# A LayerNorm's channel sums: pre-added over four chunks on GpSimd, two matmuls with ones in place of eight

## What was changed

ScalarE writes only the four squares, in fp32, to the scratch rows `Fp[0..3]`. GpSimd adds chunks pairwise in fp32, three adds for the values and three for the squares, and the last add of each writes bf16 to `hB`. TensorE sums each of the two over the 128 partitions with one matmul. What follows is as before.

```diff
     def ln_copies():
+
+        def add(out, a, b, reads, writes):
+            P.pool(lambda e: e.tensor_tensor(out=out, in0=a, in1=b, op=ALU.add), reads=reads, writes=writes)
+        f = [Fp[i][:, 0:T] for i in range(6)]
         for c in range(4):
-            P.act(lambda e, c=c: e.activation(out=hB[:, c, :], in_=acc[:, c, :], func=AF.Copy),
-                  reads=[("acc", c)], writes=B_KEYS)
-            P.act(lambda e, c=c: e.activation(out=hB[:, 4 + c, :], in_=acc[:, c, :], func=AF.Square),
-                  reads=[("acc", c)], writes=B_KEYS)
+            P.act(lambda e, c=c: e.activation(out=f[c], in_=acc[:, c, :], func=AF.Square),
+                  reads=[("acc", c)], writes=[kF(c)])
+        for c in (0, 2):
+            add(f[4 + c // 2], acc[:, c, :], acc[:, c + 1, :], [("acc", c), ("acc", c + 1)], [kF(4 + c // 2)])
+            add(f[c], f[c], f[c + 1], [kF(c), kF(c + 1)], [kF(c)])
+        add(hB[:, 0, :], f[4], f[5], [kF(4), kF(5)], B_KEYS)
+        add(hB[:, 1, :], f[0], f[2], [kF(0), kF(2)], B_KEYS)
 
     def ln_rest():
-        b1 = next_bank()
-        for c in range(4):
-            mm(psb[b1][:], ones[:], hB[:, c, :], c == 0, c == 3, ["ones"] + B_KEYS, b1)
-        b2 = next_bank()
-        for c in range(4):
-            mm(psb[b2][:], ones[:], hB[:, 4 + c, :], c == 0, c == 3, ["ones"] + B_KEYS, b2)
+        b1, b2 = next_bank(), next_bank()
+        mm(psb[b1][:], ones[:], hB[:, 0, :], True, True, ["ones"] + B_KEYS, b1)
+        mm(psb[b2][:], ones[:], hB[:, 1, :], True, True, ["ones"] + B_KEYS, b2)
```

## The program it belongs to

```python
def layernorm(x, g, b):
    mu = jnp.mean(xf, axis=-1, keepdims=True)
    var = jnp.mean(jnp.square(xf - mu), axis=-1, keepdims=True)
    return (xf - mu) * lax.rsqrt(var + EPS) * g + b

def mixer_c(a, g, w_dw, b_dw, ln_g, ln_b):
    h = a * jax.nn.sigmoid(g)
    h = causal_depthwise_conv(h, w_dw) + b_dw     # width 31
    h = layernorm(h, ln_g, ln_b)
    return jax.nn.silu(h)
```

## Where the time went without the edit

| | |
|---|---|
| three runs, us | 2725.39, 2909.41, 2972.86 |
| the profiled execution, us | 2724.2 |
| its span on the slowest core, us | 2722.7 |
| spans of the 8 cores, us | 2707.1 to 2722.7 |
| TensorE matmul busy | 2613.2 us, 96% |
| VectorE busy | 1570.8 us, 58% |
| ScalarE busy | 717.5 us, 26% |
| GpSimd busy | 281.9 us, 10% |
| share of TensorE in the chain that ended last | 84% |

### Profiler output for the unedited kernel

One profiled execution on the slowest core, in us unless ns is written; L12 is line 12 of the kernel. 1 busy time (PEld: TensorE's weight loads), 2 busy tenths in 40 slices (PEclk: granted clock), 3 DMA queues, 4 the chain that ended last, 5 costly groups with the idle time before them and its releaser, 6 DMA issues.

```text
span 2722.7 us, 38706 instructions; the slowest of 8 cores (2707.1 to 2722.7 us)
## 1 busy us (share of the span) xinstructions
PE 2613.2 (96%) x13106; PEld 1241.7 (46%) x13106; DVE 1570.8 (58%) x2362; ACT 717.5 (26%) x1243; POOL 281.9 (10%) x516
## 2 busy tenths in 40 slices
PE   6999889998999999999999999999999999999997
PEld 3584534443444444444444444444444444444443
DVE  5422595771647736586447846387365855479621
ACT  4521113221233231322213222222213222131221
POOL 3101002111011010100101001011001001010000
PEclk9999999998999999999999999999999999999999
DMA  9396889999569865674647446475555646474442
GB/s 199 65 196 148 178 208 200 194 204 235 191 181 217 237 187 196 181 215 167 199 161 232 162 148 217 160 219 174 174 183 192 201 156 208 156 199 139 150 172 87
DMA packets 151728, 496.06 MB, mean 182 GB/s; under 512 B 85200, under 2 KB 85712, under 8 KB 108400
## 3 DMA queue, kind: packets, MB, share of 16 engines
q1 hardware_dynamic: 134544, 393.27, 44.0%
q0 software_dynamic: 16992, 100.33, 20.8%
HBM read 494.26 MB, written 63.96 MB: 205 GB/s over the span
## 4 chain that ended last, share of the span: by engine, by line
PE 84%; DMA 8%; issue 3%; DVE 2%; ACT 1%; POOL 1%; DVEq 0%; SPq 0%; POOLq 0%; ACTq 0%
PE ps L372 84%; DMA sb_wr<-w_units 5%; DMA kept<-sb_wr 2%; DVE sb_acc L911 1%; PE ps L455 1%; DMA sb_wr<-kept 1%; POOL sb_rsd L416 0%; DVE sb_hnt L438 0%; DVE sb_h L777 0%; DMA sb_hA<-sb_hnt 0%; ACT sb_hnt L430 0%; DVE sb_Fall L953 0%; POOL sb_rsd L414 0%; DMA sb_h<-x 0%; DVE sb_Fall L996 0%
## 5 line engine op out<-in xcount | busy, mean ns | idle before, releaser
L372 PE MATMUL ps<-sb_hA,sb_wr 128*128 128x512 bf16 (+1 forms) x4480 | 872.4, 357 | 12.2 <-DMA sb_wr<-w_units 7.8
L372 PE MATMUL ps<-sb_hB,sb_wr 128*128 128x512 bf16 (+2 forms) x3232 | 705.0, 380 | 22.7 <-DMA sb_wr<-w_units 9.8
L911 DVE SCALAR_TENSOR_TENSOR sb_acc<-sb_hc,sb_cw,sb_acc 128x512 f32<-128x512 bf16 x960 | 663.7, 744 | 0.0
L372 PE MATMUL ps<-sb_wr,sb_actT 128*128 128x512 bf16 (+1 forms) x2876 | 637.0, 381 | 9.1 <-DVE sb_actT L804 5.1
L372 PEld LDWEIGHTS ps<-sb_hA,sb_wr 128*128 128x128 bf16 x4480 | 438.2, 98 | 439.8 <-issue 16.2
L372 PEld LDWEIGHTS ps<-sb_hB,sb_wr 128*128 128x128 bf16 x3232 | 314.7, 98 | 406.2 <-issue 42.7
L777 DVE TENSOR_TENSOR sb_h<-ps,sb_h 128x512 f32<-128x512 f32 (+1 forms) x260 | 166.9, 685 | 521.1 <-PE ps L372 520.9
L804 DVE TENSOR_TENSOR sb_actT<-ps,sb_Fall 128x512 bf16<-128x512 f32 (+2 forms) x376 | 246.8, 657 | 364.1 <-PE ps L372 325.5
L802 ACT ACTIVATE sb_Fall<-ps 128x512 f32<-128x512 f32 (+2 forms) x376 | 214.2, 571 | 919.1 <-PE ps L372 652.1
L372 PEld LDWEIGHTS ps<-sb_wr,sb_actT 128*128 128x128 bf16 (+1 forms) x2876 | 279.2, 98 | 355.3 <-issue 29.9
L430 ACT ACTIVATE sb_hnt<-sb_h 128x1024 bf16<-128x1024 f32 x161 | 168.8, 1050 | 368.1 <-DVE sb_h L777 353.6
(11 more groups left out here) (94 smaller groups left out, 929.6 us busy)
## 6 DMA issues: line engine op xcount, KB each, us to landing
sb_wr<-kept SPq DMA_DIRECT2D x232, 1024.0 KB, 6.3
sb_wr<-w_units POOLq DMA_DIRECT2D x67, 1024.0 KB, 17.7
sb_wr<-kept SPq DMA_DIRECT2D x50, 896.0 KB, 5.1
kept<-sb_wr SPq DMA_DIRECT2D x38, 1024.0 KB, 14.6
sb_g<-grow SPq DMA_DIRECT2D x38, 512.0 KB, 9.1
sb_h<-x SPq DMA_DIRECT2D x33, 512.0 KB, 10.7
out<-sb_h POOLq DMA_DIRECT2D x32, 512.0 KB, 4.2
sb_wr<-w_units POOLq DMA_DIRECT2D x14, 896.0 KB, 17.2
```

The lines of the kernel that those rows point to most:

```text
L372: P.pe(lambda e: e.matmul(out, lhsT, rhs, start=start, stop=stop), reads=reads, writes=[("ps", bank)])
L911: P.dve(lambda e: e.scalar_tensor_tensor(out=at, in0=src, scalar=col, in1=at, op0=ALU.mult, op1=ALU.add), reads=[("hc", c), "cw", ("acc", ...
```

## Timing with the edit

The edit hardly moved the run time (-0.23%).

The kernel takes 2720.16 us (median of 22 runs), 2726.80 us before (median of 22). The ratio is 0.9977, 95% interval 0.9971 to 0.9983: 6.3 us less (1.6 us either way), within 2%.

The account below looks back on a forecast made before the run. TensorE was taken to bound the kernel where the change acts. Savings of 7 x 1.3 + 0.6, about 10 us, from 2725.39 us gave 2715 us, between 2702 and 2731 us.

Parts of the forecast that it names:

- one matmul with ones costs 0.216 us: Middle tile's norm on TensorE: each matmul with ones worth about 0.216 us, six removed worth 1.3 us a tile.
- nothing behind it hides the saving: Behind the sums little is given back: TensorE can come 1.3 us sooner in a middle tile.
- ScalarE's four writes fewer save nothing: In the norm, the four copies leaving ScalarE save nothing, because nothing waits for ScalarE there.
- the normalised values still come in time in a middle tile: Middle tile: last part finished at 1445.6 us, read at 1449.0 us, so still there for TensorE coming 1.3 us sooner.
- the last tile gives half: Last tile: only half of a tile's gain was counted, 0.6 us in the sum.
- the adds stay hidden: GpSimd's adds cost nothing up to about 3.5 us each in a middle tile, some 2.3 us in the last.
- the 1 to 2 us that had been estimated: GpSimd: estimated time of each 128x512 add, for which no row of its own size existed.
- room for up to 3.5 us an add: Middle tile: about five adds must fit between near 1410 us and 1428 us, free up to about 3.5 us each.
- The feared case: GpSimd adds of about 5 us make the matmuls with ones wait some 6 us per tile: about 2765 us; no separate chance.
- 1.3 us in eight tiles: Six matmuls fewer on TensorE save 1.3 us a tile, about 10 us over eight tiles.
- the 9.7 us of the sum: Whole kernel's predicted saving: 7 x 1.3 + 0.6, given as about 10 us.

## Looking back

### Why the prediction was right, and where its sum was too large

**The main cause: TensorE's time in the middle and late tiles.** The kernel became 6.3 us faster because TensorE, which hardly stops there (6.0 us of waits from 1130 to 2500 us on the slowest core before, 3.4 us after), has six matmuls fewer per tile. From the third tile's norm to the end every core is faster, by 7.0 us in the mean (1603.0 to 1596.0 us), and the profiles say why: the stretch of matmuls with ones went from 1.73 to 0.44 us in each of five tiles, the third to the seventh, 6.45 us, and the last tile gave 0.64 us, 7.1 us together. With the eight matmuls cut to two alone, without any add, the whole kernel gained the same 6.3 us (2 to 10) and the part behind the third norm 6.6 us. With 48 matmuls with ones more in the fourth and fifth tile the kernel took 10.6 us more (7 to 15), where 48 times 0.216 us are 10.4.

**Step by step.** The prediction was 2715 us, 10 us less, between 2702 and 2731 us. The range also holds a kernel that gains nothing, so that the measured 2720.2 us lies in it says little; the steps say more. That one matmul with ones costs 0.216 us and that nothing behind it hides the saving: right in the middle tiles, as above. That ScalarE's four writes fewer save nothing: borne out, since the gain came with all eight of its writes in place. That the normalised values still come in time in a middle tile: right, 2.1 us ahead of their reader. That the last tile gives half: right, 0.64 us of 1.29, because the chain from the sums to the normalised values ends the wait there, and the wait grew from 2.74 to 3.39 us on the core where both were read.

**That the adds stay hidden:** right in the middle tiles, but for 0.1 us each. One took 1.27 us, inside the 1 to 2 us that had been estimated; the only row then was an add of one column, 0.27 us, and nothing led from it to this size, so that hit was luck. The step did not hang on it, since the prediction had room for up to 3.5 us an add. The last add ended 12.5 us before its sum was read, 4.1 us in the last tile. With the six adds beside all eight matmuls the kernel took 1.9 us more (0.8 less to 4.4 more), and 0.1 us more from one tile to the next. The feared case, adds of 5 us that hold the matmuls with ones up, did not come.

**The term that was too large** is "1.3 us in eight tiles", about 10 us against 6.3 (4.7 to 7.9) measured. The first two tiles were counted in full, 2.6 us. In the profiled runs the mean time to the third norm hardly moved (1112.9 to 1112.5 us), and the whole measured gain is less than the 7.0 us of the later part. Two things were overlooked there. TensorE waits for first loads of weights in these tiles (19.3 us from 400 to 1130 us on the slowest core before), so its time alone does not pace them, and what is saved there comes back as waiting: up to 1130 us TensorE waited 77.2 us before in the mean of the cores and 79.0 us after, and 79.6 us with the cut to two matmuls alone, where no add is in the way. In kernels whose first tiles were left as they were it was 76.7 and 76.8 us. With 48 matmuls with ones more in the first two tiles, 10.4 us of TensorE's time, the cores took 7.0 us more in the mean (5.6 to 8.4), and 10.4 us more (9.1 to 11.7) with the same 48 in two middle tiles. And GpSimd issues those loads in its own program order, so adds can stand in front of them: on one core a load went out 3.2 us late, judged by the distance between the loads before. That this order can cost time is shown: with 24 adds in the first tile alone the kernel took 29 us more, five loads left together behind them, and TensorE waited 16.93 us for the first on one core, while with the same 24 adds in the fourth tile it took 1.6 us more, from 1.9 less to 5.2 more. The prediction had checked only whether the sums themselves would be late, not what GpSimd's list holds behind the adds.

**What stays open** is how much of the missing 3 us the adds took. With the cut to two matmuls alone the cores gained 7.3 us in the mean (5.6 to 9.0), so 2.4 us of the 9.7 us of the sum were missing without any add. With the six adds beside all eight matmuls the cores took 1.1 us more in the mean (0.0 to 2.3), of which 0.1 us in each middle tile is shown. That the small delay of the loads in the change itself costs anything is argued from the large one, not shown.

### What to carry to other kernels

A saving on the engine that sets the pace counts in full only in the tiles where that engine hardly ever waits: cut the run at a mark that every tile has, and count tiles by stage instead of all of them. Before work is moved to an idle engine, read that engine's list behind the place where it goes: an engine with 10% of busy time may issue loads that somebody waits for, and the cost of moved work is then not its own time but the delay of what stands behind it. Where few us are at stake, look at a stretch on which the cores agree: behind the third norm they lay within 4 us before and 2 us after, ahead of it within 14 and 22 us. The mean of the cores, and TensorE's waits summed over a stage, told what the time of the slowest core could not.

### What was not expected of the hardware

GpSimd's adds slow VectorE's taps where they overlap. GpSimd's and VectorE's timelines of the kernel after, core 7:

```profile
1338.40 1.28 POOL L976 TENSOR_TENSOR sb_Fall<-sb_acc 128x512 f32<-128x512 f32 x1
```

```profile
1337.76 3.15 DVE L911 SCALAR_TENSOR_TENSOR sb_acc<-sb_hc,sb_cw,sb_acc 128x512 f32<-128x512 bf16 x3
...
1341.43 2.06 DVE L911 SCALAR_TENSOR_TENSOR sb_acc<-sb_hc,sb_cw,sb_acc 128x512 f32<-128x512 bf16 x3
```

Three taps took 3.15 us with an add among them and 2.06 us without: 1.1 us longer, most of the add's 1.28 us. The page's busy time of all taps rose from 663.7 to 672.5 us. This agrees with the Trainium skill, SBUF — State Buffer, section "Who interferes with whom": a VectorE instruction with two SBUF inputs contends with a GpSimd instruction that reads SBUF. TensorE feels little of it, but not nothing. On core 1, in the kernel before and in the kernel with the six adds beside all eight matmuls, the same three taps of a middle tile, and the add among them:

```profile
1969.20 2.07 DVE L911 SCALAR_TENSOR_TENSOR sb_acc<-sb_hc,sb_cw,sb_acc 128x512 f32<-128x512 bf16 x3
```

```profile
1987.16 3.15 DVE L911 SCALAR_TENSOR_TENSOR sb_acc<-sb_hc,sb_cw,sb_acc 128x512 f32<-128x512 bf16 x3
1987.81 1.28 POOL L981 TENSOR_TENSOR sb_Fall<-sb_acc 128x512 f32<-128x512 f32 x1
```

Counted from the tile's first matmul with ones, TensorE's matmuls start as before until about 3 us behind the start of this add, and 0.11 us later from there on: the whole of what the adds add to this tile (316.56 to 316.67 us).
